# Seven block products for eight in the input projections of two feed-forward networks

**Profile.** The page is one execution under the profiler, slowest core; times in us unless marked ns, Lnnn a source line. Parts: engine busy times, 40 slices in busy tenths (PEclk is TensorE's granted clock), DMA queues, the critical chain, the costliest instruction groups (busy, mean ns, idle before and its releaser), DMA issues.

```text
span 2016.0 us, 26937 instructions
## 1 busy us (share of the span) xinstructions
PE 2005.9 (99%) x8866; PEld 1661.1 (82%) x8866; DVE 1319.4 (65%) x2059; ACT 1068.3 (53%) x1885; POOL 50.0 (2%) x86
## 2 busy tenths in 40 slices
PE   9999999999999999999999999999999999999998
PEld 7888888888888888888888888888888888888886
DVE  6655555667767776667777676765556655687685
ACT  7545555555555564445444564665555555555553
POOL 1000000000000011110000000000000000000000
PEclk9999999999999999999999999999999999999999
DMA  8787777777665678987878787586766777666564
GB/s 307 225 231 228 216 220 214 225 224 239 199 209 188 220 219 247 283 244 216 230 228 230 218 246 236 177 263 210 217 213 213 222 226 215 211 221 219 182 213 147
DMA packets 262224, 448.08 MB, mean 222 GB/s; under 512 B 17656, under 2 KB 59896, under 8 KB 261760
## 3 DMA queue, kind: packets, MB, share of 16 engines
q1 hardware_dynamic: 257520, 435.09, 70.2%
q0 software_dynamic: 4336, 11.82, 2.9%
q10 hardware_dynamic: 288, 0.16, 0.0%
HBM read 419.47 MB, written 27.51 MB: 222 GB/s over the span
## 4 chain that ended last, share of the span: by engine, by line
PE 98%; DMA 1%; DVE 0%; ACT 0%; SPq 0%; issue 0%; DVEq 0%; ACTq 0%
PE acc L1432 31%; PE acc L1434 31%; PE acc L1433 31%; PE tp L1466 1%; PE tp L1467 1%; PE tp L1465 1%; PE tp L1612 1%; PE tp L1625 1%; PE acc L1466 1%; PE acc L1467 1%; PE acc L1465 1%; DMA turned_blocks<-Zmix 0%; DMA raw<-in_w_out 0%; DMA raw<-in_ffn_w_in 0%; PE tp L1534 0%; DVE h L1152 0%
## 5 line engine op out<-in xcount | busy, mean ns | idle before, releaser
L945 DVE TENSOR_TENSOR WL<-raw,WH 128x512 fp32r<-128x512 f32 x1080 | 730.3, 690 | 537.5 <-ACT WH L650 536.0
L650 ACT ACTIVATE WH<-raw 128x512 fp32r<-128x512 f32 x1080 | 671.0, 630 | 691.6 <-PE acc L1434 591.0
L1432 PE MATMUL acc<-WH,XH 128*128 128x512 f32 x2030 | 794.3, 391 | 0.4 <-DVE WL L945 0.3
L1434 PE MATMUL acc<-WH,XL 128*128 128x512 f32 x2030 | 790.1, 389 | 0.0
L1433 PE MATMUL acc<-WL,XH 128*128 128x512 f32 x2030 | 790.1, 389 | 0.0
L1432 PEld LDWEIGHTS acc<-WH,XH 128*128 128x128 f32 x2030 | 381.1, 188 | 80.0 <-issue 1.1
L1434 PEld LDWEIGHTS acc<-WH,XL 128*128 128x128 f32 x2030 | 381.1, 188 | 79.3
L1433 PEld LDWEIGHTS acc<-WL,XH 128*128 128x128 f32 x2030 | 381.2, 188 | 78.7
L657 ACT ACTIVATE WH<-raw 128x512 fp32r<-128x512 f32 x312 | 188.9, 629 | 126.9 <-PE acc L1434 103.1
L952 DVE TENSOR_TENSOR WL<-raw,WH 128x512 fp32r<-128x512 f32 x280 | 183.0, 688 | 73.0 <-ACT WH L657 72.9
L1432 PE MATMUL acc<-WH,MH 128*128 128x512 f32 x560 | 217.9, 389 | 0.0
(11 more groups left out here) (158 smaller groups left out, 1072.6 us busy)
## 6 DMA issues: line engine op xcount, KB each, us to landing
raw<-in_ffn_w_in SPq DMA_DIRECT2D x350, 512.0 KB, 3.8
raw<-in_ffn_w_out SPq DMA_DIRECT2D x176, 512.0 KB, 3.9
raw<-in_w_in SPq DMA_DIRECT2D x136, 512.0 KB, 5.3
turned_blocks<-Z SPq DMA_DIRECT2D x33, 512.0 KB, 3.1
Y<-turned_blocks SPq DMA_DIRECT2D x132, 128.0 KB, 4.6
raw<-in_w_out SPq DMA_DIRECT2D x32, 512.0 KB, 4.1
raw<-in_w_up_a SPq DMA_DIRECT2D x16, 512.0 KB, 5.0
raw<-in_w_up_b SPq DMA_DIRECT2D x16, 512.0 KB, 4.6
```

The lines of the kernel that those rows point to most:

```text
L650: act.activation(weight_hi(c), raw[:, piece_of(c) % RAW, c % 2, :], ACT.Copy).then_inc(hi_ready, 1)
L945: dve.tensor_tensor(weight_lo(c), raw[:, piece_of(c) % RAW, c % 2, :], weight_hi(c).bitcast(F32), ALU.subtract).then_inc(lo_ready, 1)
L1432: pe.matmul(a, hi[:, tok], weight_hi(c), start=first, stop=False, skip_group_check=again)
L1434: return pe.matmul(a, lo[:, tok], weight_hi(c), start=False, stop=last, skip_group_check=again)
```

**Old kernel.**

| | before |
|---|---|
| median of 3 runs | 2018.22 us |
| profiled execution: time, span | 2017.83 us, 2016.0 us |
| PE (TensorE matmul) busy | 2005.9 us, 99%, 8866 matmuls |
| DVE (VectorE) busy | 1319.4 us, 65% |
| ACT (ScalarE) busy | 1068.3 us, 53% |
| DMA | 448.08 MB, mean 222 GB/s |
| chain that ended last | PE 98%, DMA 1% |

**Computes.**

```
def swiglu_ffn(x, w_in, w_out):              # x 256 x 2048, w_in 2048 x 11264, w_out 5632 x 2048
    g, u = jnp.split(x @ w_in, 2, axis=-1)
    return (jax.nn.silu(g) * u) @ w_out

h = h + 0.5 * rms_norm(swiglu_ffn(rms_norm(h, ffn1_pre_g), ffn1_w_in, ffn1_w_out), ffn1_post_g)
h = h + rms_norm(hybrid_mixer(rms_norm(h, mix_pre_g), w_in, ...), mix_post_g)
h = h + 0.5 * rms_norm(swiglu_ffn(rms_norm(h, ffn2_pre_g), ffn2_w_in, ffn2_w_out), ffn2_post_g)
```

**Change tried.** In pairs 2 to 9 of each input projection (eight of the eleven) the first four chunks of gate and up block are multiplied in seven block products for two chunks at a time: the two token tiles, two chunks, and the two blocks are the 2 x 2 x 2 of the scheme. The products of pair p+1 are run between the chunks of pair p's up block, and the gathering is done in PSUM: a bank is copied to where the next product is added to it (five copies on ScalarE), and the up block's two banks are seeded by one addition on VectorE. The weights of the four chunks go into tiles of their own (SL, SR), and four differences are formed from them on VectorE. Sums of the activations are formed once per projection. The remaining 12 chunks of a block are loaded as before. In the repeated part, the low halves of two chunks are subtracted in one operation (`joined_lo`). Two matmuls per projection begin two banks. The bookkeeping that counts operations and pieces is left out here.

```diff
+MIXED = (("r", 0, 0), ("s", B11, 2), ("r", 1, 4), ("s", T2, 6), ("s", B21, 8), ("r", 2, 10), ("s", T3, 12), ("s", B22, 14),
+         ("r", 3, 16), ("s", T1, 18), ("s", T4, 20), ("r", 4, 24), ("r", 5, 26))
+GATE_OPS = 12
+MIXED_OPS = 28
+LOOP_OPS = GATE_OPS + MIXED_OPS
+LOOP_PIECES = 12
+O_GATE1 = 2 * DC
+O_MIXED1 = O_GATE1 + DC + 4
+O_LOOP = O_MIXED1 + MIXED_OPS
...
+            def load_part(piece, weights, block, k, di=0):
+
+                sp.wait_ge(lo_ready, ops_through(piece - RAW) + LOOP_OPS * di)
+                src = weights[bass.ds(block, 1), k:k + 2, :, :].rearrange("b c p n -> p (b c) n")
+                sp.dma_start(raw[:, piece % RAW, :, :], src).then_inc(raw_landed[piece % RAW], 16)
+
+            def load_sums(c, weights, block, part, di=0):
+
+                sp.wait_ge(lo_ready, c - 4 + LOOP_OPS * di)
+                half = part % 2 * 2
+                src = weights[bass.ds(block + part // 2 * PAIRS, 1), half:half + 2, :, :].rearrange("b c p n -> p (b c) n")
+                sp.dma_start((SL, SR)[part // 2][:, half:half + 2, :], src).then_inc(sums_landed, 16)
...
+                piece = piece_of(c_in)
+                for j in range(8):
+                    load_part(piece + O_GATE1 // 2 + j, wi, 1, 2 * j)
+                    if 2 <= j < 6:
+                        load_sums(c_in + O_GATE1, wi, 2, j - 2)
+                for j in range(2):
+                    load_part(piece + P_LOOP - 8 + j, wi, 1 + PAIRS, 2 * j)
+                load_mixed(piece + P_LOOP - 6, wi, 1 + PAIRS, z0 + 1)
+                with sp.Fori(0, LOOPS) as i:
+                    for j in range(6):
+                        load_part(piece + P_LOOP + j, wi, i + 2, 4 + 2 * j, i)
+                        if j >= 2:
+                            load_sums(c_in + O_LOOP, wi, i + 3, j - 2, i)
+                    load_mixed(piece + P_LOOP + 6, wi, i + 2 + PAIRS, z0 + 2, i)
+                for j in range(6):
+                    load_part(piece + P_PAIR9 + j, wi, PAIRS - 2, 4 + 2 * j)
+                load_mixed(piece + P_PAIR9 + 6, wi, 2 * PAIRS - 2, z0 + PAIRS - 2)
...
+            def copy_bank(done_at, out, bank, di):
+
+                act.wait_ge(chunk_done, done_at + LOOP_OPS * di)
+                act.activation(out, tp[:, bank, :], ACT.Copy).then_inc(copied, 1)
+
+            def mixed_hi(c, piece, d, b, norm, units, first, di=0):
+
+                left = 2 * (b % 2)
+                for kind, j, o in MIXED:
+                    if o == 6:
+                        silu_gate(b, norm, units, di)
+                    if o == 10:
+                        if d:
+                            act.wait_ge(seeded, d + di)
+                        copy_bank(c + 4, tp[:, 1, :], 0, di)
+                        act.wait_ge(acc_freed[b % 2], freed_before(b) + TT + TT * di)
+                        copy_bank(c + 4, acc[:, left, :], 0, di)
+                    if o == 14:
+                        copy_bank(c + 8, tp[:, 2, :], 1, di)
+                    if o == 20:
+                        copy_bank(c + 14, acc[:, left + 1, :], 2, di)
+                    if o == 26:
+                        copy_bank(c + 20, TX[:, 0, :], 3, di)
+                    if kind == "r":
+                        piece_hi(c + o, piece + j, di)
+                    else:
+                        if j == B11:
+                            act.wait_ge(sums_landed, 64 * (d + 1) + 64 * di)
+                        if j in (T1, T2, T3, T4):
+                            act.wait_ge(x_ready, 4 * d + j_step(j) + 4 * di)
+                        act.wait_ge(chunk_done, c + o + 2 - WS + LOOP_OPS * di)
+                        at = (c + o) % WS
+                        act.activation(WH[:, at:at + 2, :], operand(j), ACT.Copy).then_inc(hi_ready, 4 if j == T4 else 2)
+                    if j == 3 and kind == "r":
+                        fetched_hi(Y, units - 1, MH, first + 4 * di, di)
...
-            def two_lo(op, two):
+            def two_lo(op, two, di=0, count=2):
 
                 at = op % WS
-                dve.wait_ge(hi_ready, op + 2)
-                dve.tensor_tensor(WL[:, at:at + 2, :], two, WH[:, at:at + 2, :].bitcast(F32), ALU.subtract).then_inc(lo_ready, 2)
+                dve.wait_ge(hi_ready, op + count + LOOP_OPS * di)
+                dve.tensor_tensor(WL[:, at:at + 2, :], two, WH[:, at:at + 2, :].bitcast(F32), ALU.subtract).then_inc(lo_ready, count)
+
+            def form_t(group, d, di=0):
+
+                if group == T1:
+                    dve.wait_ge(sums_landed, 64 * (d + 1) + 64 * di)
+                    if d:
+                        dve.wait_ge(seeded, d + di)
+                else:
+                    dve.wait_ge(x_ready, 4 * d + j_step(group) - 1 + 4 * di)
+                x, y = {T1: (SR[:, 0:4:2, :], SL[:, 0:4:2, :]), T2: (SR[:, 1:4:2, :], TX[:, 0:2, :]),
+                        T3: (SR[:, 1:4:2, :], SR[:, 0:4:2, :]), T4: (SL[:, 1:4:2, :], TX[:, 2:4, :])}[group]
+                dve.tensor_tensor(operand(group), x, y, ALU.subtract).then_inc(x_ready, 1)
+
+            def seed_right(c, b, d, di=0):
+
+                dve.wait_ge(chunk_done, c + LOOP_OPS * di)
+                dve.wait_ge(copied, 5 * (d + 1) + 5 * di)
+                dve.tensor_tensor(acc[:, 2 * (b % 2):2 * (b % 2) + 2, :], tp[:, 1:3, :],
+                                  TX[:, 0, :].unsqueeze(1).broadcast_to([P, 2, NB]), ALU.add).then_inc(seeded, 1)
+
+            def joined_lo(op, piece, di=0):
+
+                two_lo(op, raw[:, piece % RAW, :, :], di)
+
+            def mixed_lo(c, piece, d, z, first, di=0):
+
+                for kind, j, o in MIXED:
+                    if kind == "r":
+                        joined_lo(c + o, piece + j, di)
+                    else:
+                        two_lo(c + o, operand(j), di, 4 if j == T4 else 2)
+                    if (kind, j) == ("s", B11):
+                        form_t(T3, d, di)
+                    if (kind, j) == ("s", B21):
+                        form_t(T4, d, di)
+                    if (kind, j) == ("r", 3):
+                        fetched_lo(Y, z, MH, ML, first + 4 * di, di)
...
+                last, piece, first = PAIRS - 1, piece_of(c_in), (LOOPS + 1) * (n // 2)
+                for j in range(8):
+                    piece_lo(c_in + O_GATE1 + 2 * j, piece + O_GATE1 // 2 + j)
+                    if j == 1:
+                        dve.wait_ge(xt_lo, DC + UNITS * n)
+                        form_sums(3 * (n // 2), XH[:, 0:4, :], XL[:, 0:4, :])
+                    if j == 4:
+                        gate_times_up(b_in + 1, norm)
+                    if j == 5:
+                        split_sums(3 * (n // 2), MH[:, FC - 4:FC, :], ML[:, FC - 4:FC, :])
+                    if j == 6:
+                        form_t(T1, first)
+                    if j == 7:
+                        form_t(T2, first)
+                for j in range(2):
+                    piece_lo(c_in + O_MIXED1 - 4 + 2 * j, piece + P_LOOP - 8 + j)
+                mixed_lo(c_in + O_MIXED1, piece + P_LOOP - 6, first, m0, 0)
+                with dve.Fori(0, LOOPS) as i:
+                    for j in range(6):
+                        joined_lo(c_in + O_LOOP + 2 * j, piece + P_LOOP + j, i)
+                        if j == 3:
+                            gate_times_up(b_in + 3, norm, i)
+                            seed_right(c_in + O_LOOP, b_in + 5, first, i)
+                        if j == 4:
+                            form_t(T1, first + 1, i)
+                        if j == 5:
+                            form_t(T2, first + 1, i)
+                    mixed_lo(c_in + O_LOOP + GATE_OPS, piece + P_LOOP + 6, first + 1, m0 + 1, 4, i)
...
-            def product(out, op, hi, lo, first, last):
-
-                pe.wait_ge(lo_ready, op + 1)
-                pe.matmul(out, hi, weight_hi(op), start=first, stop=False)
-                pe.matmul(out, hi, weight_lo(op), start=False, stop=False)
-                return pe.matmul(out, lo, weight_hi(op), start=False, stop=last)
+            def product(out, op, hi, lo, first, last, di=0, again=False):
+
+                pe.wait_ge(lo_ready, op + 1 + LOOP_OPS * di)
+                pe.matmul(out, hi, weight_hi(op), start=first, stop=False, skip_group_check=again)
+                pe.matmul(out, hi, weight_lo(op), start=False, stop=False, skip_group_check=again)
+                return pe.matmul(out, lo, weight_hi(op), start=False, stop=last, skip_group_check=again)
+
+            def products(op, group, d, b, di):
+
+                left = 2 * (b % 2)
+                out = {B11: tp[:, 0, :], T2: tp[:, 1, :], B21: acc[:, left, :], T3: tp[:, 2, :], B22: tp[:, 1, :], T1: tp[:, 3, :],
+                       T4: acc[:, left + 1, :]}[group]
+                if group in (T2, B21, T3, T4):
+                    pe.wait_ge(copied, 5 * d + {T2: 1, B21: 2, T3: 3, T4: 4}[group] + 5 * di)
+                if group == T1 and d:
+                    pe.wait_ge(seeded, d + di)
```

(173 more changed lines are left out.)

87 lines of the change are left out of this document (50 added, 37 removed).

**Outcome.** New time over old: 0.9899, so faster.

The kernel takes 1998.03 us (median of 4 runs, 1997.3 to 1998.38) where it took 2018.22: 20.2 us less, a ratio of 0.9899 with a 95% interval from 0.9882 to 0.9916. The profiled execution took 1998.38 us, its span is 1996.6 us.

What follows compares the result with a forecast made beforehand. TensorE, never idle in the input projections, was taken as the bound: 2018.2 us less 20.8 for 92 matmuls gives 1997.4, plus about 1 for stalls. Predicted 1998.2 us, range 1996.0 to 2005.0.

Steps and rivals of the forecast that it cites:

- The count: In eight of eleven pairs of each input projection, net 92 fewer TensorE matmuls at 0.2262 us each: 20.8 us less.
- VectorE and ScalarE fit: Per changed pair of 42.1 us, VectorE needs 33.7 us (80%) and ScalarE about 28, so both keep up.
- The stalls: At the two beginnings of the repeated part, about 1 us added in all.
- The ring's lead: Before the gate's chunks, eight slots give up to 10.9 us of lead; the loads bunched there take 10.8 us.
- The slower side: VectorE, awaiting four extra loads, stalls TensorE over 1.3 us in each of 16 pairs; 2023.0 us at 1.6; chance 0.05.
- The joined subtraction: On VectorE, 12 operations per pair, each 1024 wide at 1.226 us, counted within its 29.4 us of wide work.

**Why the prediction was right.**

The main cause: TensorE is busy from end to end, before and after, and 92 matmuls fewer at the measured 0.2262 us each are 20.8 us; 20.2 us were measured. With those matmuls put back alone, by running one of the seven products twice, the kernel took 2019.05 us against 2017.67 before the change, so the whole gain is in them. The forecast was 1998.2 us and 1998.03 were measured; that it is so near is luck in the last tenths, since the runs themselves lie between 1997.3 and 1998.38 us.

- The count. The forecast took 6 matmuls in each of 8 pairs of 2 projections and set against them 4 that only mark banks: 92. The instruction counts of the profile, 8866 and 8774, show it. The 96 put back cost 21.0 us, 0.219 us each. The Trainium skill's page "TensorE: Matmul & The Clock Gate", section "Back-to-back issue gap", gives about 131 ns for each matmul of 512 columns in a sustained stream with weight loads; by that figure the 92 would be worth an estimated 12.1 us. The trace does not agree: 884 matmuls in 200 us are 226 ns each, and the measured gain goes with the trace. The spacing of a matmul by itself in that section of the Trainium skill, about 216 ns, is nearer.

- VectorE and ScalarE fit. Forecast were 33.7 us of VectorE in a pair of 42.1 us, 80%; measured are 152.87 us in 200 us, 76%, or 32.2 us a pair. It is a little less than forecast because operations on two chunks at once, in a row, start 1.13 to 1.14 us apart, though each is listed with 1.22; in the pair from 225 us these overlaps come to 1.4 us. For ScalarE about 28 us a pair were forecast and 120.86 in 200, or 25.4, measured; its operations in a row overlap too, by 2.1 us in that pair.

- The stalls. About 1 us was set aside for them, put at the beginning of the repeated part in each of the two projections. By the starts of the matmuls, TensorE loses 0.3 us at the first of these beginnings (at 114 us), nothing at the second, and about 0.85 us inside the repeated part, at 335 us, behind a load that took 11.5 us to land. The size was right, one of the two places was not.

- The ring's lead. The forecast allowed up to 10.9 us of lead before the gate's chunks, eight slots of six matmuls. The trace shows about 2.7 us at the sixth pair of the gate's chunks and 0.56 us behind the last product in the up block. The forecast overstated the lead, in two ways. At the gate's chunks the ring was not full: ScalarE waited 1.98 us for a load at 231 us, and from 232.55 to 246.63 us VectorE worked without a break, where the forecast had it busy for 85%. Behind the last product a slot is passed on late: a chunk of a product is three matmuls and not six, and the last product takes four places of the ring for two chunks, so that only 12 matmuls, 2.7 us, lie between the last matmul on the slots and the first on the two chunks that fill them again. It did not matter for the time, since even 0.56 us is enough.

- The slower side. The forecast said that VectorE, holding the first of a pair's four differences until four extra loads have landed, could make TensorE wait over 1.3 us in each of 16 pairs. This did not come up: in the changed kernel VectorE waited for these loads in three places, 0.7 us in all. Such a hold does cost time, and its room is small. With the first difference formed twice more, a hold of 2.4 us where the lead is 2.7, the kernel took 2003.84 us; with it formed four times more, a hold of 4.9 us, 2041.69 us, which is slower than before the change (about 9 us of this is the lower clock behind some of the waits). Late loads themselves were not tried.

- The joined subtraction. The forecast counted it as VectorE's relief only. With each chunk's low half subtracted apart again, and nothing else changed, the kernel took 1997.3 us, the same. When the third of the three matmuls was left out in the seven products, joining cost about 9 us (1956.9 us joined, 1948.22 apart), because the first chunk of two is released only with the second.

**What to carry to other kernels.**

Where one engine is busy from end to end at a steady spacing, count the instructions that leave it, times that spacing, and then check the lead at each hand-over, not the busy share of the helpers: here VectorE at 76% with 10 us free in a pair had 0.56 us of lead at one place and 2.7 us at another. Joining two operations saves the joining engine time but releases both results at the end of the second; behind a stretch in which the consumer takes its input faster, keep them apart. To see how much room is left after a change, hold the suspected helper by a known amount and see where the time begins to move: here 2.4 us of holding in each of 16 pairs cost 5.8 us, and 4.9 us cost 43.7.

**What the runs showed of the hardware.**

The loads bunched up more than their mean tells. In the repeated part four extra loads of 512 KB come with the gate's chunks, and the rate between 195 and 279.6 us (two pairs, 40 equal slices, GB/s), after the change and then before it, was:

```profile
GB/s 396 404 335 205 369 323 2 40 78 181 78 228 0 0 110 381 295 365 406 393 393 394 327 214 314 360 101 22 54 195 15 232 0 0 143 385 313 372 406 397
```

```profile
GB/s 273 354 177 136 236 287 236 211 154 210 240 165 154 212 213 231 68 258 314 251 224 330 316 239 230 100 160 90 332 319 167 230 218 235 125 150 233 209 225 378
```

After the change it runs at up to 406 GB/s where the extra loads run and falls to nothing at times in the rest of a pair, at nearly the same mean (231 and 222 GB/s). The median load into the ring took 5.3 us to land between 120 and 440 us, where it took 4.0.

A wait of TensorE can cost more than its length. With the first difference formed four times more on VectorE, TensorE waited 4.2 us in one place in the first input projection, and the granted clock (the last column but two), full until then, was lower in the 10 us from 120 us on and full again behind them:

```profile
115.00:120.00 5.00, 3.06 (x13) 2.17 (x12) 4.90 (x6) 3.17 (x5) 0.00 (x0) 1.00 0.94 303
120.00:125.00 5.00, 2.67 (x6) 2.15 (x7) 5.00 (x6) 0.08 (x1) 0.00 (x0) 0.63 0.52 109
125.00:130.00 5.00, 5.00 (x17) 3.91 (x16) 2.95 (x3) 2.07 (x3) 0.00 (x0) 0.69 0.67 161
130.00:135.00 5.00, 5.00 (x24) 4.14 (x23) 4.19 (x4) 3.38 (x7) 0.00 (x0) 1.00 0.25 95
```

A mean of 0.63 and 0.69 is a part of each stretch at the lower level of 1.2 GHz; 17 matmuls are counted in the second of these stretches, where 24 are in the next, at the full clock. The four waits of 1.5 to 2.0 us in the following pairs did not bring it down. But it was lower again in four later places, for 3.4 us each (from 346.6, 1421.8, 1469.5 and 1650.4 us), with waits of 2.1 to 3.1 us there, while beside a wait of 2.8 us at 1604 us it stayed full. So the length of the wait alone does not say, in these runs, whether the clock goes down.
